# Convolution output of the even mixer: whole-bank evictions into a staging tile, and SBUF to SBUF copies that sort the channels

### What does this kernel compute?

```python
def conv_module(u, gate, conv_w, conv_b, norm_g, norm_b):
    h = u * jax.nn.sigmoid(gate)
    pad = CONV_WIDTH // 2
    h = lax.conv_general_dilated(h, conv_w[:, None, :], window_strides=(1,), padding=((pad, pad),),
                                 dimension_numbers=('NWC', 'WIO', 'NWC'),
                                 feature_group_count=h.shape[-1]) + conv_b
    return jax.nn.silu(layer_norm(h, norm_g, norm_b))

def conv_pool_mixer(x, w_in, conv_w, conv_b, norm_g, norm_b, pool_w, pool_scale, w_out):
    proj = x @ w_in
    u = proj[..., :D_CONV]
    gate = proj[..., D_CONV:2 * D_CONV]
    hp = proj[..., 2 * D_CONV:]
    a = conv_module(u, gate, conv_w, conv_b, norm_g, norm_b)
    b = pool_module(hp, pool_w, pool_scale)
    return jnp.concatenate([a, b], -1) @ w_out
```

### What was edited?

Each bank is evicted by one instruction over all 128 partitions into a staging tile CE, one of three places, which are those of the diagonals DG. SyncE then issues 16 copies per chunk, each of 32 partitions by 384 values of fp32 (48 KB), from CE to CO, which is now stored phase by phase. The users of CO read it in views of four runs of 128 values, and wait for the copies. ScalarE and VectorE wait for the chunk's last bank before they evict. The evictions no longer wait for the end of the pooling; the copies of chunk 2 do. The diagonals of chunk 3 wait for the copies of chunk 0.

```diff
-        self.CO = [self.view(o, (T,), F32) for o in (wo, wo + 15360, go + 8704, go + 14848)]
+        self.CO = [self.view(o, (4, 384), F32) for o in (wo, wo + 15360, go + 8704, go + 14848)]
+        self.CE = [self.view(go + o, (4, 384), F32) for o in (0, 22528, 31232)]
 ...
-        src = self.CO[c][:, tb * TB:(tb + 1) * TB] if sub == 'conv' else self.X[:, c, tb * TB:(tb + 1) * TB]
+        src = self.X[:, c, tb * TB:(tb + 1) * TB]
         t = self.ln_tile(sub, tb, c)
         if sub == 'conv' and c >= 3:
             e.wait_ge(*self.ln_out.at((sub, tb, c - 3)))
         elif self.conv_before:
             e.wait_ge(*self.ln_out.at(self.conv_before))
-        if sub in ('conv', 0):
+        if sub == 'conv':
+            e.tensor_tensor(out=self.phases(t), in0=self.conv_cols(c, tb), in1=self.phases(self.MEAN), op=ALU.subtract).then_inc(*self.ln_cent.up((sub, tb, c)))
 ...
     def act_conv_norm(self, e, tb, c):
         e.wait_ge(*self.ln_norm.at(('conv', tb, c)))
-        e.activation(out=self.H[:, c, tb * TB:(tb + 1) * TB], in_=self.ln_tile('conv', tb, c), func=AF.Silu, scale=self.vcol(CO_CNG + c),
+        e.activation(out=self.H[:, c, tb * TB:(tb + 1) * TB].rearrange("p (s r n) -> p r s n", s=2, r=4),
+                     in_=self.ln_tile('conv', tb, c).rearrange("p (r s n) -> p r s n", r=4, s=2), func=AF.Silu, scale=self.vcol(CO_CNG + c),
                      bias=self.vcol(CO_CNB + c)).then_inc(*self.ln_out.up(('conv', tb, c)))
 
-    def conv_piece(self, i, q, f):
-
-        src = self.ps[self.CONV_BANKS[i][q]][32 * f:32 * f + 32, 0:384].rearrange("p (s n) -> p s n", s=6)
-        dst = self.CO[i][32 * q:32 * q + 32, :].rearrange("p (s r n) -> p r s n", s=6, r=4)[:, f, :, :]
-        return dst, src, self.VEC[32 * f:32 * f + 32, CO_CB + 4 * i + q:CO_CB + 4 * i + q + 1]
+    def conv_cols(self, c, tb):
+
+        return self.CO[c][:, :, tb * 128:(tb + 1) * 128]
+
+    def phases(self, t):
+
+        return t.rearrange("p (r n) -> p r n", r=4)
 
     def act_conv(self, e, i):
-        if i == 2:
-            e.wait_ge(*self.dt_done.at(3))
+        e.wait_ge(*self.filled.at(('cv', i, 3)))
         for q in range(2):
-            e.wait_ge(*self.filled.at(('cv', i, q)))
-            for f in range(4):
-                dst, src, bias = self.conv_piece(i, q, f)
-                o = e.activation(out=dst, in_=src, func=AF.Identity, bias=bias, scale=1.0)
-            o.then_inc(*self.conv_a.up((i, q)))
+            e.activation(out=self.CE[i % 3][:, q, :], in_=self.ps[self.CONV_BANKS[i][q]][:, 0:384], func=AF.Identity, bias=self.vcol(CO_CB + 4 * i + q),
+                         scale=1.0).then_inc(*self.conv_a.up((i, q)))
 
     def dve_conv(self, e, i):
-        if i == 2:
-            e.wait_ge(*self.dt_done.at(3))
+        e.wait_ge(*self.filled.at(('cv', i, 3)))
         for q in range(2, 4):
-            e.wait_ge(*self.filled.at(('cv', i, q)))
-            for f in range(4):
-                dst, src, bias = self.conv_piece(i, q, f)
-                o = e.tensor_scalar_add(out=dst, in0=src, scalar1=bias)
-            o.then_inc(*self.conv_d.up((i, q)))
+            e.tensor_scalar_add(out=self.CE[i % 3][:, q, :], in0=self.ps[self.CONV_BANKS[i][q]][:, 0:384],
+                                scalar1=self.vcol(CO_CB + 4 * i + q)).then_inc(*self.conv_d.up((i, q)))
+
+    def sp_mixer(self, e):
+
+        for i in range(4):
+            for q in (0, 2, 1, 3):
+                if i == 2 and q == 0:
+                    e.wait_ge(*self.dt_done.at(3))
+                e.wait_ge(*(self.conv_a if q < 2 else self.conv_d).at((i, q)))
+                for f in range(4):
+                    e.dma_start(out=self.CO[i][32 * q:32 * q + 32, f, :], in_=self.CE[i % 3][32 * f:32 * f + 32, q, :]).then_inc(*self.conv_in[i].up((q, f), 16))
 
     def act_conv_sq(self, e, tb, c):
         i, was = self.xb_ring.take(('conv', tb, c), self.filled, ('ssq', 'conv', tb, c))
         e.wait_ge(*(was or self.filled.at(('ssq', 0, 2, KC - 1))))
-        e.wait_ge(*self.conv_a.at((c, 1)))
-        e.wait_ge(*self.conv_d.at((c, 3)))
-        e.activation(out=self.XB[2 * i + 1], in_=self.CO[c][:, tb * TB:(tb + 1) * TB], func=AF.Square).then_inc(*self.ln_sq.up(('conv', tb, c)))
+        e.wait_ge(*self.conv_in[c].at((3, 3)))
+        e.activation(out=self.phases(self.XB[2 * i + 1]), in_=self.conv_cols(c, tb), func=AF.Square).then_inc(*self.ln_sq.up(('conv', tb, c)))
 ...
-        e.tensor_copy(out=self.XB[2 * self.xb[('conv', tb, c)]], in_=self.CO[c][:, tb * TB:(tb + 1) * TB]).then_inc(*self.conv_cast.up(('conv', tb, c)))
+        e.tensor_copy(out=self.phases(self.XB[2 * self.xb[('conv', tb, c)]]), in_=self.conv_cols(c, tb)).then_inc(*self.conv_cast.up(('conv', tb, c)))
 ...
-            e.wait_ge(*(self.filled.at(('y', 0, 7, min(i, 1))) if i < 3 else self.filled.at(('cv', 0, 3))))
+            e.wait_ge(*(self.filled.at(('y', 0, 7, min(i, 1))) if i < 3 else self.conv_in[0].at((3, 3))))
 ...
     def sp(self, e):
         self.sp_load(e)
+        self.sp_mixer(e)
```

More of the change, by code:

```diff
@@ L265, in signals @@
         self.mod_a, self.sigm, self.pa_done, self.wp_done = s('mod_a'), s('sigm'), s('pa_done'), s('wp_done')
+        self.conv_in = [s('conv_in%d' % i) for i in range(4)]
         self.conv_a, self.lat_done, self.lat_sq = s('conv_a'), s('lat_done'), s('lat_sq')
@@ L544, in dve_ln_centre @@
             e.wait_ge(*self.ln_out.at(self.conv_before))
-        if sub in ('conv', 0):
+        if sub == 'conv':
+            e.tensor_tensor(out=self.phases(t), in0=self.conv_cols(c, tb), in1=self.phases(self.MEAN), op=ALU.subtract).then_inc(*self.ln_cent.up((sub, tb, c)))
+        elif sub == 0:
             e.tensor_tensor(out=t, in0=src, in1=self.MEAN, op=ALU.subtract).then_inc(*self.ln_cent.up((sub, tb, c)))
```

### What does the profiler show before the change?

How to read it: one execution, slowest core, us unless ns; L and a number is a source line. 1 busy time by engine, 2 the same in 40 slices (tenths; PEclk the granted TensorE clock), 3 DMA queues, 4 the chain that set the end, 5 groups by cost and what they waited for, 6 DMA issues and landing times.

```text
span 2040.4 us, 30133 instructions; the slowest of 8 cores (2033.9 to 2040.4 us)
## 1 busy us (share of the span) xinstructions
PE 1869.3 (92%) x10604; PEld 893.6 (44%) x10796; DVE 906.0 (44%) x1373; ACT 724.0 (35%) x1121; POOL 330.1 (16%) x383
## 2 busy tenths in 40 slices
PE   2999999998689999999999999888888889999995
PEld 1444444444234444444444444334444434444442
DVE  1222226778683222257312216746666574122157
ACT  1223113345772111134211113556666473111133
POOL 1110024700100101244000024300000000000233
PEclk9999999999899999999999999999999899999998
DMA  9977673830244755606332310556667742423112
GB/s 181 199 119 112 105 108 63 134 59 3 40 74 77 115 97 84 107 20 114 56 51 36 57 29 1 103 94 119 120 118 123 128 83 37 68 39 55 32 42 83
DMA packets 161537, 167.46 MB, mean 82 GB/s; under 512 B 126248, under 2 KB 126956, under 8 KB 161136
## 3 DMA queue, kind: packets, MB, share of 16 engines
q0 software_dynamic: 31424, 119.35, 35.9%
q1 hardware_dynamic: 129968, 46.17, 10.8%
HBM read 245.97 MB, written 8.26 MB: 125 GB/s over the span
## 4 chain that ended last, share of the span: by engine, by line
PE 78%; DVE 8%; issue 6%; ACT 4%; DMA 3%; SPq 0%; POOL 0%; DVEq 0%; ACTq 0%; POOLq 0%
PE ps L701 45%; PE ps L713 21%; DMA big<-w_ada 2%; DVE big L1542 2%; PE ps L833 1%; PE ps L362 1%; PE ps L1423 1%; DVE big L548 1%; PE ps L1422 1%; PE ps L1226 1%; PE ps L1478 1%; PE ps L845 1%; DMA big<-big 1%; DVE big L634 1%; ACT big L1505 1%
## 5 line engine op out<-in xcount | busy, mean ns | idle before, releaser
L701 PE MATMUL ps<-big 128*128 128x512 bf16 x4133 | 910.6, 380 | 8.8 <-DVE big L419 3.4
L701 PEld LDWEIGHTS ps<-big 128*128 128x128 bf16 x4224 | 412.3, 98 | 498.7 <-issue 8.0
L757 DVE TENSOR_TENSOR big<-ps,big 128x512 bf16<-128x512 f32 x264 | 182.4, 691 | 683.9 <-PE ps L701 670.9
L713 PE MATMUL ps<-big 128*128 128x512 bf16 x2064 | 456.1, 379 | 2.6
L740 ACT ACTIVATE big<-ps 128x512 f32<-128x512 f32 x264 | 157.3, 596 | 688.2 <-PE ps L701 688.1
L713 PEld LDWEIGHTS ps<-big 128*128 128x128 bf16 x2112 | 205.9, 98 | 246.8
L634 DVE SCALAR_TENSOR_TENSOR big<-ps,big 128x512 f32<-128x512 f32 x144 | 107.5, 748 | 219.2 <-PE ps L713 198.5
L685 POOL DMA_DIRECT2D big<-w x88 | 47.3, 547 | 756.4 <-PE ps L701 307.1
L454 ACT ACTIVATE big<-big 128x512 bf16<-128x512 f32 x96 | 67.0, 698 | 229.5 <-DVE big L634 198.5
L561 DVE SCALAR_TENSOR_TENSOR big<-big 128x512 f32<-128x512 f32 x144 | 133.5, 927 | 23.5 <-ACT big L529 10.8
L1542 DVE TENSOR_REDUCE big<-ps 128x1 f32<-128x1536 f32 x64 | 112.4, 1756 | 63.1 <-PE ps L1423 63.0
(11 more groups left out here) (157 smaller groups left out, 1310.6 us busy)
## 6 DMA issues: line engine op xcount, KB each, us to landing
big<-w POOLq DMA_DIRECT2D x88, 512.0 KB, 7.2
big<-w_ada POOLq DMA_DIRECT2D x72, 512.0 KB, 9.6
big<-w POOLq DMA_DIRECT2D x32, 704.0 KB, 7.2
big<-xT SPq DMA_DIRECT2D x6, 1024.0 KB, 16.8
yT<-big SPq DMA_DIRECT2D x24, 256.0 KB, 2.0
big<-cp_w_in POOLq DMA_DIRECT2D x6, 512.0 KB, 13.6
big<-cp_w_out POOLq DMA_DIRECT2D x4, 512.0 KB, 15.8
big<-w_o POOLq DMA_DIRECT2D x4, 512.0 KB, 11.6
```

Of the source, the lines that this page charges most:

```text
L701: o = e.matmul(self.ps[b[m]], lhsT=self.WJ[j % NSLOT][:, m, k, :], rhs=self.H[:, k, sl], start=k == 0, stop=k == KC - 1)
L713: o = e.matmul(self.ps[b], lhsT=self.WC[c][:, j, :], rhs=self.G[:, tb, j, :], start=j == 0, stop=j == NJ - 1)
L757: e.tensor_tensor(out=self.G[:, tb, j, :], in0=self.ps[self.bank[('up', f, j, tb, 1)]], in1=self.TA[self.ta[('up', f, j, tb)]], op=ALU.mul ...
```

### What were the times without the change?

| | |
|---|---|
| median of 3 runs | 2040.98 us |
| the profiled execution, its time | 2041.91 us |
| its span on the slowest core (cores 2033.9 to 2040.4) | 2040.4 us |
| TensorE, matmuls | 1869.3 us busy (92%) |
| VectorE | 906.0 us (44%) |
| ScalarE | 724.0 us (35%) |
| GpSimd | 330.1 us (16%) |
| DMA, mean | 82 GB/s |

### What did the forecast say?

TensorE was taken to run gapless only while banks come free, then the eviction and copy chain to the normalisation sets the end. Gains of 1 us (chunk 0) and 2 us (normalisation) sum to 3: 2038 us, between 2031 and 2046.

### Did it help?

Run time went up by 1.0%.

The kernel after takes 2060.34 us (median of its runs, lowest 2058.12) against 2040.98 before: ratio 1.0103, 95% interval 1.009 to 1.0116, some 20 us slower. The medians are over all runs, while the ratio leaves out runs in which the cores of one die were slower (2267.23 us after; 2076.36 and 2311.68 before). The forecast was 2038, between 2031 and 2046.

The account below looks back on a forecast made before the run.

Parts of the forecast that it names:

- A whole bank evicted in the time of one piece: Mixer evictions: a bank costs one piece (0.58 us ScalarE, 0.63 VectorE) in place of four, about 3.5 us less per chunk.
- The copies' rate, 0.4 us per issue: SyncE's copies from CE to CO: 0.4 us between issues, so 16 copies take 6.4 us.
- The landing of 2.0 us: SyncE's copies: each lands 2.0 us after its issue, so chunk 3's, issued until 511.0, land at 513.
- The queue before the normalisation: Copies of chunks 2 and 3 run from 498.2 to 511.0; normalisation starts near 514 in place of 516.1: 2 us gained.
- its rival: Before the normalisation: 1 us per copy, 32 copies from 498 to 530, kernel 2058 us; no chance of its own given.
- The diagonals' wait: Behind chunk 0: chunk 3's diagonals wait for 16 copies, to about 473, so 1 us of TensorE's earlier resumption is counted.
- The strided views cost nothing: Users of CO: the strided views keep their 512 elements and cost nothing much.
- The weight loads may take back a part: DMA during the copies: weight loads overlap them and may take back part of the gain; no size given.

### Why was the prediction wrong?

The forecast was 2038 us, 3 below the kernel before; it took 2060.34, 20 above. The main cause is the number of copies times SyncE's time to issue one. It takes 0.63 to 0.65 us from one copy to the next, 10 us for the 16 of a chunk, and the square, the cast and the diagonals wait for the last of them. With the same bytes in 4 copies per chunk, which leaves the channels unsorted, the kernel took 2039.06 us; with the 16 copies at half the bytes it stayed at 2060.06.

- **A whole bank evicted in the time of one piece: right.** ScalarE's median went from 0.572 us for 32 partitions to 0.574 for 128, VectorE's from 0.614 to 0.613. Behind chunk 0 TensorE waited 0.90 us in place of 2.76. The forecast had TensorE resume 1.9 us sooner; the gain was 3.3, since behind the longer wait the granted clock had been 0.53 for 3.6 us and behind the shorter it stayed at 1.00.
- **The copies' rate, 0.4 us per issue: the step that failed.** It was taken from the output stores, whose issue takes 0.33 us; other stores of the kernel before took 0.38 to 0.40 us and 0.47 to 0.56. A copy between SBUF places takes 0.59, and 0.63 to 0.65 from start to start. For 16 copies that is 10 us and not 6.4. The landing of 2.0 us was right (1.9). That SyncE issues the copies one after another, and that the last landing releases the users, was right too.
- **The queue before the normalisation: mis-sized by the same rate, and by one chunk.** The forecast let chunk 2's copies start as soon as the pooling ended, and counted 32 copies up to the normalisation. The 16 of chunk 1 stand ahead of them and were left out. At 0.65 us they keep SyncE busy from 497.66 us until 508, though the pooling ends at 502.7, and 48 stand in one row: 48 times 0.65 is 31 us, from 497.66 to 529, plus 1.9 to land. By an estimate from these numbers the rate is the larger part: 48 copies at 0.4 us would have ended at 517, some 12 us sooner, and 32 at 0.65 from the pooling's end at 523.5, some 6 sooner. In the kernel after the normalisation starts 41.67 us after the second convolution's start in place of 30.29: 11.4 us lost where 2 were to be gained. The forecast named this mechanism as its rival, at 1 us for each of 32 copies and a kernel of 2058 us, and put it outside its range. It came about at a smaller price for more copies, and with a wait of the diagonals that the rival did not count, so that 2058 lay near 2060.34 in part by luck.
- **The diagonals' wait: seen, and much too small.** Chunk 0's copies were to be there at the time at which the diagonals had started before, so that a gain of 1 us was left. They landed 11.5 us after the first issue and not 8, the diagonals waited 6.42 us and TensorE 5.93 for the product behind them in VectorE's order. With the staging place apart from the diagonals the kernel took 2052.05 us. The stretch from the first to the second convolution was then 24.13 us against 32.42: the wait cost 8.3 us, the 3.3 that the faster evictions gain in that stretch (27.47 us in the kernel before) and 5 more. 2.16 us of it are not the wait but the clock behind it: 24 matmuls took 7.50 us in place of 5.34, at a granted clock of 0.50 in their first half.
- **The strided views cost nothing: right.** With pieces written straight into the phase-ordered chunk and no copies, the kernel took 2041.58 us.
- **The weight loads may take back a part: right in kind, but behind the issues in the kernel after.** It showed once the issues were few: with 4 copies per chunk (channels unsorted) one copy, issued 1.6 us behind a 512 KB load, landed after 8.26 us; with the load issued later the longest took 3.5 us and the kernel 2033.72 us in place of 2039.06, 7 us below the kernel before. So much the shorter evictions can be worth where the issues are few, against the 3 us of the forecast. The Trainium skill (DMA: Bandwidth & Descriptors, Issuing engines are not separate DMA queues) states that DMAs from all engines run on the same 16 DMA engines and interleave; the 8.26 and 3.5 us of these two kernels agree.

### What carries over to other kernels?

Cost a set of small DMAs by their number on one issuing engine, with the issue time of a transfer of the same kind, and lay them in the queue with all that stand ahead: 16 copies took 10 us here, at 48 KB each and at 24, and the 64 of the mixer made the kernel 20 us slower although every eviction became shorter. Where copies must be many, two engines can share the issues (2043.66 us against 2060.34). And a staging place that overlays a tile which is written next makes the copy's latency a wait of that writer: it alone cost 8 us.

### What did the runs show of the hardware that was not expected?

- A DMA from SBUF to SBUF occupied SyncE for 0.59 us at 32 partitions of 1536 bytes, 0.59 at 768 bytes, and 0.555 at 128 partitions of 1536 bytes, against 0.33 for a store of 128 partitions of 2048 bytes to the output. Another store of the same kernel, of 64 partitions of 2048 bytes, took 0.47 to 0.56 us. For the copies neither halving the row nor four times the partitions changes much; what sets the issue's time was not tried.
- ScalarE and SyncE issued such copies at the same time at 0.61 us each.
- A copy of 192 KB issued 1.6 us behind a 512 KB weight load of another queue took 8.26 us to land. With that load issued later the longest took 3.5 us and the median 2.4.
- A wait of TensorE of 2.76 us was followed by 3.6 us at a granted clock of 0.53, one of 5.93 us by 3.8 us at 0.50 (the level of 1.2 GHz), while after one of 0.90 us it stayed at 1.00. The matmuls behind the two longer waits took 1.5 and 2.2 us more than at full clock; behind a like wait with half the bytes copied (5.80 us) it was 2.65.
